# Attention stage: the blocks of queries of each head taken in the order 7, 0, 6, 1, 5, 2, 4, 3

### What does this kernel compute?

```
for blk in range(t // Q_BLOCK):
    q0 = blk * Q_BLOCK
    k_end = q0 + Q_BLOCK
    qb = q[:, q0:k_end]
    kb = k_sh[:, :k_end]
    vb = v_sh[:, :k_end]
    s = jnp.einsum('bqhd,bkhd->bhqk', qb, kb) * scale
    s = s.reshape(bsz, B_HEADS, 2, Q_BLOCK, k_end)
    s = jnp.where(allowed, s + bias[None, :, None], -jnp.inf)
    p = jax.nn.softmax(s, axis=-1)
    attn = p[:, :, 0] - lam_full * p[:, :, 1]
    o = jnp.einsum('bhqk,bkhe->bqhe', attn, vb)
    o = o * lax.rsqrt(jnp.mean(o * o, axis=-1, keepdims=True) + SUBLN_EPS)
    o = o * subln_g * (1.0 - lambda_init)
    outs.append(o)
```

### What does the change do?

The list of blocks of a head becomes 7, 0, 6, 1, 5, 2, 4, 3. Whatever was tied to block 0 or block 7 as the first or last of a head is tied to `FIRST` (7) and `LAST` (3). A pair of blocks that is loaded together is now p and 7-p, no longer 2p and 2p+1, so the queries are stored in pieces of 128 columns (high part, low part) where they were stored by 256, and the three transfers for each half of a pair are made of two runs for each partition: 1 KB (it was one run of 2 KB) and 512 B (one of 1 KB).

```
@@ class Queries
-        self.parts = [... .rearrange("p (b w n) -> p b w n", w=2, n=2 * P) for i in range(2)]
+        self.parts = [... .rearrange("p (b w n) -> p b w n", w=2, n=P) for i in range(2)]
...
-            ac.do.activation(self.parts[n % 2][:, :, 0, :], tiles(self.product.view(n), 2 * P), ACT.Copy, ...)
+            ac.do.activation(self.parts[n % 2][:, :, 0, :], tiles(self.product.view(n), P), ACT.Copy, ...)
...
@@ class Heads
+    ORDER = [b for pair in range(TT // 2) for b in (TT - 1 - pair, pair)]
+    FIRST, LAST = ORDER[0], ORDER[-1]
...
-        self.blocks = [(h, b) for h in range(HEADS_B) for b in range(TT)]
+        self.blocks = [(h, b) for h in range(HEADS_B) for b in self.ORDER]
...
     def at(self, h, b):
-        return h * TT + b
+        return h * TT + self.ORDER.index(b)
...
@@ fetch_queries
-            self.k.mm(("scored", h2, 2 * p2 + 1, 1))
+            self.k.mm(("scored", h2, p2, 1))
-        store = self.proj.q_store[h][:, pair * HALF:(pair + 1) * HALF].rearrange("p (w n) -> p w n", w=2)
+        store = self.proj.q_store[h].rearrange("p (b w n) -> p b w n", w=2, n=P)[:, pair:TT - pair:TT - 1 - 2 * pair]
...
-                sp.do.dma_start(self.q_in_f32[i % 2][other, s, w], store[own, 1 - w])
+                sp.do.dma_start(self.q_in_f32[i % 2][other, s, :, w], store[own, :, 1 - w])
...
@@ scores_pe
-        at = slice((b % 2) * P, (b % 2 + 1) * P)
+        right = int(b >= TT // 2)
...
-                    done = pe.do.matmul(unit[:, c0:min(c0 + HALF, n)], q[:, s, w, at],
+                    done = pe.do.matmul(unit[:, c0:min(c0 + HALF, n)], q[:, s, right, w],
...
@@ give_back_pe, weigh_ac, weigh_ve, give_back_ve, fetch_head
-        TT - 1
+        self.LAST
@@ weigh_ve, scores_po
-        b == 0
+        b == self.FIRST
```

More of the change, by code:

```diff
@@ L3198, in __init__ @@
         flat = proj.k.x_t.rearrange("p j n -> p (j n)").bitcast(F32R)
-        self.parts = [flat[:, i * 2 * T:(i + 1) * 2 * T].rearrange("p (b w n) -> p b w n", w=2, n=2 * P) for i in range(2)]
+        self.parts = [flat[:, i * 2 * T:(i + 1) * 2 * T].rearrange("p (b w n) -> p b w n", w=2, n=P) for i in range(2)]
     def sync(self, sp):
@@ L3228, in scalar @@
                 ac.wait_ge(*proj.q_stored[n % 2](n - 2))
-            ac.do.activation(self.parts[n % 2][:, :, 0, :], tiles(self.product.view(n), 2 * P), ACT.Copy, scale=HEAD ** -0.5).then_inc(
+            ac.do.activation(self.parts[n % 2][:, :, 0, :], tiles(self.product.view(n), P), ACT.Copy, scale=HEAD ** -0.5).then_inc(
                 *proj.query_high.mark(n))
@@ L3236, in vector @@
             ve.wait_ge(*proj.query_high(n))
-            ve.do.scalar_tensor_tensor(out=self.parts[n % 2][:, :, 1, :], in0=tiles(self.product.view(n), 2 * P), scalar=HEAD ** -0.5,
+            ve.do.scalar_tensor_tensor(out=self.parts[n % 2][:, :, 1, :], in0=tiles(self.product.view(n), P), scalar=HEAD ** -0.5,
                                        in1=self.parts[n % 2][:, :, 0, :], op0=ALU.mult, op1=ALU.subtract).then_inc(
@@ L3258, in __init__ @@
         q_at = [k.area((14 + i) * T, T) for i in range(2)]
-        self.q_in_f32, self.q = ([v.rearrange("p (s w n) -> p s w n", s=2, w=2) for v in at]
+        self.q_in_f32, self.q = ([v.rearrange("p (s b w n) -> p s b w n", s=2, b=2, w=2) for v in at]
                                  for at in (q_at, [v.bitcast(F32R) for v in q_at]))
@@ L3309, in fetch_head @@
         if h >= 2:
-            sp.wait_ge(*self.score.done((h - 2, TT - 1, 1)))
+            sp.wait_ge(*self.score.done((h - 2, self.LAST, 1)))
         sp.do.dma_start(self.bias[i], window).then_inc(*self.window_in[i].mark(h))
@@ L3314, in fetch_head @@
         if h >= 2:
-            sp.wait_ge(*k.mm(("weighed", h - 2, TT - 1)))
+            sp.wait_ge(*k.mm(("weighed", h - 2, self.LAST)))
         sp.do.dma_start(self.v[i], self.proj.v_store[h]).then_inc(*self.v_in[i].mark(h))
@@ L3323, in fetch_queries @@
             h2, p2 = divmod(i - 2, TT // 2)
-            sp.wait_ge(*self.k.mm(("scored", h2, 2 * p2 + 1, 1)))
-        store = self.proj.q_store[h][:, pair * HALF:(pair + 1) * HALF].rearrange("p (w n) -> p w n", w=2)
+            sp.wait_ge(*self.k.mm(("scored", h2, p2, 1)))
+        store = self.proj.q_store[h].rearrange("p (b w n) -> p b w n", w=2, n=P)[:, pair:TT - pair:TT - 1 - 2 * pair]
         for s in range(2):
@@ L3329, in fetch_queries @@
             for w in range(2):
-                sp.do.dma_start(self.q_in_f32[i % 2][other, s, w], store[own, 1 - w]).then_inc(*self.q_in[i % 2].mark((i, s, w)))
+                sp.do.dma_start(self.q_in_f32[i % 2][other, s, :, w], store[own, :, 1 - w]).then_inc(*self.q_in[i % 2].mark((i, s, w)))
     def tensor(self, pe):
@@ L3375, in give_back_pe @@
     def give_back_pe(self, pe, h, b):
-        if b < TT - 1:
+        if b != self.LAST:
             return
@@ L3415, in weigh_ac @@
             *self.on_scalar.mark(("square", h, b)))
-        if b == TT - 1:
+        if b == self.LAST:
             ac.wait_ge(*self.on_vector(("inverse", h)))
@@ L3469, in weigh_ve @@
         ve.wait_ge(*k.mm(("weighed", h, b)))
-        if h >= 2 and b == 0:
+        if h >= 2 and b == self.FIRST:
             ve.wait_ge(*k.mm(("o_turned", h - 2)))
@@ L3499, in scores_po @@
     def scores_po(self, po, h, b):
-        if b == 0:
+        if b == self.FIRST:
             po.wait_ge(*self.window_in[h % 2](h))
```

### What did one profiled run look like?

How to read it: one execution, slowest core, us unless ns; L and a number is a source line. 1 busy time by engine, 2 the same in 40 slices (tenths; PEclk the granted TensorE clock), 3 DMA queues, 4 the chain that set the end, 5 groups by cost and what they waited for, 6 DMA issues and landing times.

```text
span 3911.9 us, 58873 instructions
## 1 busy us (share of the span) xinstructions
PE 3525.2 (90%) x25622; PEld 2927.8 (75%) x25622; DVE 1663.2 (43%) x2587; ACT 1474.1 (38%) x2478; POOL 926.2 (24%) x424
## 2 busy tenths in 40 slices
PE   6998898999689999689999999999677879999997
PEld 5687777777488888567888888788566668888885
DVE  3624445552367777563111114411677551112125
ACT  4624344553454644334121122521566342212123
POOL 4220244344000000234222223421000433222222
PEclk9998899999799999899999999999888989999998
DMA  5110223453411110222111112323422322111112
GB/s 178 54 49 22 81 86 114 139 161 117 147 41 57 35 67 14 104 81 70 49 49 49 49 49 78 122 86 117 127 81 71 129 65 70 49 49 49 49 60 86
DMA packets 145825, 308.11 MB, mean 79 GB/s; under 512 B 14072, under 2 KB 71672, under 8 KB 144416
## 3 DMA queue, kind: packets, MB, share of 16 engines
q1 hardware_dynamic: 145568, 304.35, 24.3%
HBM read 253.93 MB, written 55.09 MB: 79 GB/s over the span
## 4 chain that ended last, share of the span: by engine, by line
PE 73%; DVE 15%; ACT 9%; issue 2%; POOL 1%; DMA 1%; SPq 0%; DVEq 0%; ACTq 0%
PE psum L480 60%; PE psum L2455 3%; DVE arena_float L3447 2%; DVE rena_float L523 1%; PE psum L2365 1%; PE psum L2572 1%; PE psum L3371 1%; ACT arena_float L2328 1%; PE psum L3350 1%; DVE tmp L2981 1%; ACT x_t L709 1%; DVE reset L523 1%; ACT arena_float L3399 1%; DVE arena_float L3464 1%; PE psum L2258 1%
## 5 line engine op out<-in xcount | busy, mean ns | idle before, releaser
L480 PE MATMUL psum<-arena_float32r,arena_float32r 128*128 128x512 f32 x11328 | 2633.6, 394 | 82.1 <-POOL arena_float32r L419 36.8
L480 PEld LDWEIGHTS psum<-arena_float32r,arena_float32r 128*128 128x128 f32 x11328 | 2147.7, 190 | 555.8 <-POOL arena_float32r L419 40.4
L419 POOL TENSOR_TENSOR arena_float32r<-rena_float,arena_float32r 128x1024 fp32r<-128x1024 f32 x340 | 831.5, 2449 | 1681.1 <-ACT arena_float32r L412 1680.8
L412 ACT CAST arena_float32r<-rena_float 128x1024 fp32r<-128x1024 f32 x340 | 354.8, 1047 | 575.3 <-DMA rena_float<-in_w_down 299.1
L2981 DVE TENSOR_TENSOR tmp<-tmp 128x512 f32<-128x512 f32 x128 | 104.6, 849 | 510.1 <-ACT tmp L2968 510.1
L2455 PE MATMUL psum<-rena_float,rena_float 64*64 64x64 f32 x7168 | 225.9, 220 | 24.0 <-DVE rena_float L2507 12.7
L2968 ACT ACTIVATE tmp<-psum 128x512 f32<-128x512 f32 x128 | 71.4, 597 | 465.8 <-PE psum L480 465.8
L2455 PEld LDWEIGHTS psum<-rena_float,rena_float 64*64 64x64 f32 x7168 | 216.6, 135 | 32.9 <-DVE rena_float L2507 15.1
L3029 DVE TENSOR_TENSOR x_t<-x_t,psum 128x1024 f32<-128x1024 f32 (+1 forms) x64 | 61.1, 954 | 389.4 <-PE psum L480 389.4
L2850 POOL TENSOR_TENSOR arena_float32r<-x_t,arena_float32r 128x512 fp32r<-128x512 f32 x8 | 12.6, 1572 | 661.8 <-ACT arena_float32r L2844 661.8
L1834 DVE SCALAR_TENSOR_TENSOR rena_float<-x_t,vec,rena_float 128x511 f32<-128x511 f32 (+1 forms) x96 | 99.2, 1048 | 92.9 <-ACT rena_float L1827 92.9
(11 more groups left out here) (343 smaller groups left out, 3234.7 us busy)
## 6 DMA issues: line engine op xcount, KB each, us to landing
rena_float<-in_w_up SPq DMA_DIRECT2D x80, 512.0 KB, 3.5
rena_float<-in_w_down SPq DMA_DIRECT2D x80, 512.0 KB, 3.5
rena_float<-in_w_in SPq DMA_DIRECT2D x32, 512.0 KB, 3.5
rena_float<-in_w_kv SPq DMA_DIRECT2D x24, 512.0 KB, 3.5
x_t<-in_x_t SPq DMA_DIRECT2D x32, 256.0 KB, 5.9
rena_float<-in_w_out SPq DMA_DIRECT2D x16, 512.0 KB, 3.4
rena_float<-in_w_ple_gate SPq DMA_DIRECT2D x16, 512.0 KB, 3.5
rena_float<-in_w_r SPq DMA_DIRECT2D x16, 512.0 KB, 4.0
```

The costliest lines, as they stand in the source:

```text
L412: ac.do.copy(self.split(i)[0], self.whole(i)).then_inc(*self.high.mark(i))
L419: po.do.tensor_tensor(low, self.whole(i), high, ALU.subtract).then_inc(*self.low.mark(i))
L480: done = pe.do.matmul(out[:, half(h if self.h is None else n % 2)], part[:, kk, cols], x[:, kk, half(h)], start=first, stop=kk == self.kt ...
```

### How long did it take before?

| what | value |
|---|---|
| median of 3 runs | 3914.16 us (3913.95 to 3923.16) |
| the profiled execution, its time and its span | 3913.66 us, 3911.9 us |
| busy share of the span: PE, PEld, DVE, ACT, POOL | 90%, 75%, 43%, 38%, 24% |
| attention steps, from the first score matmul to the last | 2753.0 to 3023.3 us |
| stretch 2760 to 3030 us: PE, DVE, ACT busy | 196.32, 206.87, 172.35 of 270 us |
| the same stretch: granted TensorE clock, DMA share | 0.88, 0.30 |

### Did it help?

Change in run time: +0.96%.

The changed kernel takes 3956.77 us (median of 4 runs, 3948.8 to 3960.79) against 3914.46 us for the kernel before: a ratio of 1.0096, 95% interval 1.0077 to 1.0115. The medians are 42.3 us apart; by the ratio it is slower by some 38 us. The profiled execution took 3948.8 us, the fastest of the four, with a span of 3947.0 us, 35.1 us over the span before.

What follows compares the result with a forecast made beforehand. The prediction took VectorE to pace the attention stage, with only its idle time able to move. Its terms, -15 + 13 + 4 - 3 - 3 = -4 us, gave 3910 us, with 3897 to 3924 us holding it 8 times in 10.

Steps and rivals of the forecast that it cites:

- VectorE sets the pace, and only its idle time can move.: Attention stage, 35.4 us a head: VectorE is busiest, no instruction is added or removed, so only its idle time changes.
- I take back about 15 us: Attention stage: alternation evens out VectorE's waits for weighed output, 22.6 us in 22 waits, and recovers about 15 us.
- The strongest rival: Weighed-output waits move behind long copies, only 5 us won, 3924 us or more; chance 0.22 for slower by over 0.3%.
- Small new waits for the next long scores, "some 4 us": Attention stage: where a long block's copy and weighing gate the next long scores, small new waits add some 4 us.
- The turn of a head, +13 us for the square.: Step 2 of the next head: VectorE's variance waits longer for ScalarE's square, about 1.8 us per turn, 13 in all.
- The transpose of the finished head stays a wait: At a head's closing: the wait for the transpose of its finished output stays, with no term in the sum.
- The ends, -6 us.: Stage ends: draining 512 keys, not 1,024, saves an estimated 3 us; a long first block hides late queries, counted 3.
- Storage and shorter transfers cost nothing.: Query transfers: their smaller runs are hidden by the fetch two pairs ahead, with no term in the sum.

### Why was the prediction wrong?

The prediction was 3910 us, within 3897 to 3924; the changed kernel took 3956.77 us, a ratio of 1.0096 (1.0077 to 1.0115).

**The cause.** ScalarE's program order puts, in every step, the two exponentials of block i ahead of the copy of the transposed map of block i-2. An order that alternates long and short makes blocks i and i-2 both long in every other step. The copy of up to 1,024 keys then stands behind exponentials of up to 1,024; TensorE idles until the copy is done, then weighs the long block (multiplies it by the values), and only behind that computes the next long scores, and VectorE, which sets the pace, waits for both. With the copy alone moved ahead of the exponentials, the alternating order takes 3903.01 us, a ratio of 0.9952 (0.9937 to 0.9967), and VectorE's wait for the weighed output is 2.4 us in place of 37.9. With the same move in rising order the kernel takes 3904.56 us, ratio 0.9968 (0.9955 to 0.9981), the same within the measurement. So it is not the alternation by itself, but alternation that puts a long copy behind long exponentials, because its period is the pipeline's own distance of two steps. The order 7, 6, 0, 1, 5, 4, 2, 3, in which blocks two steps apart are of unlike length, took 3913.97 us, ratio 0.9991 (0.9979 to 1.0003).

**VectorE sets the pace, and only its idle time can move.** Right. Its busy time per head is 27.0 us against 26.9, and its five waits in this stage (for the weighed output, scores, square, transposes of the finished head and exponentials) grew from 54.6 to 89.2 us, by 34.6 us. The stage, from its first score matmul to the last transposes of a finished head, grew by 33.2 us (286.2 to 319.4). The 35.4 us given for a head before was one of the longer ones; five heads took 34.8 us each.

**"I take back about 15 us" of the waits for weighed output: the step that failed.** They rose by 13.8 us, 24.1 to 37.9. The prediction compared what TensorE and VectorE do in one step and stopped there. TensorE's weighing starts after ScalarE's copy, and the copy after the exponentials; that third engine's order was left out of this term, though the next term used it for the square. With the copy out of the way the term is about right: between the rising and the alternating order, both with the copy first, this wait falls by 12.8 us (15.2 to 2.4) and the stage by 5.4 us (273.9 to 268.5). The strongest rival that the prediction named (the waits move behind the long copies) had the right mechanism, with 3924 us or more, and was given too little weight: it assumed that some of the waits would still be won, when they grew.

**Small new waits for the next long scores, "some 4 us".** Right in kind, too small. The waits for scores rose by 10.2 us (7.8 to 18.0) although one of 4.9 us went; without that one they rose by 15.1. Those for exponentials rose by 3.2. The waits for scores are the tail of the same chain, since TensorE takes the next scores only after the late weighing: with the copy first they are 4.9 us.

**The turn of a head, +13 us for the square.** When a head is finished, its variance waits for ScalarE's last square, which now stands behind longer exponentials and a longer copy. Right: 4.0 to 17.6 us, +13.6. It was a second cost, apart from the late weighing.

**"The transpose of the finished head stays a wait", at no change.** It fell by 6.2 us. Before, these transposes waited for ScalarE's copy (29.6 us of TensorE's idle time in seven turns); in the changed kernel short blocks stand in that step and they wait for VectorE alone. They also ran more of the time at the high clock, 11.0 us in all against 14.7. With the short block first in each pair the square's wait went down to 3.7 us, but the transposes' rose to 20.3 us, and the kernel took 3943.86 us (1.0073, interval 1.0056 to 1.0090). With two long and two short in turn both were low, 3.8 and 13.3 us. So each wait at the turn follows the blocks whose exponentials and copy ScalarE has in that step.

**The ends, -6 us.** Right in sign, with -3.6 us by an estimate. The drain of 3 us was given without its working. From the first score matmul to the first closing of a head (the transposes of its output) the kernel before took 47.2 us, the changed one 57.3; between the last two closings 30.7 and 26.2. Together the two ends hold the work of two heads and grew by 5.6 us, where two heads in the middle grew by 9.2: 3.6 us less. TensorE's one wait of 4.4 us for queries in the stretch from 2760 us is gone, and with it VectorE's of 4.9 us for scores.

**Storage and shorter transfers cost nothing.** Right: with the storage alone the kernel takes 3919.06 us, ratio 0.9997 (0.9987 to 1.0007).

**TensorE's clock** had no term, and should have had one. In the changed kernel TensorE idled for 2.11 us in one step in which a short block is scored, and the stretch behind it was granted 0.50, that is 1.2 GHz (window, us, busy us of PE, PEld, DVE, ACT, POOL, granted clock, DMA share, GB/s):

```profile
2935.00:2936.10 1.10, 0.00 (x0) 0.00 (x0) 0.92 (x6) 1.10 (x4) 0.00 (x0) 0.99 0.24 78
2936.10:2939.50 3.40, 3.32 (x17) 3.35 (x17) 1.00 (x1) 1.69 (x7) 0.00 (x0) 0.50 0.39 113
```

The 14 weighing matmuls of block 6 (896 keys) took 3.09 us there and 1.73 us at the high level (granted 1.00, 2.4 GHz). Not every such gap was followed by the low clock. Of the eight heads' weighings of block 6 three took 1.73 us, though TensorE had idled for 2.5 us before each, and the other five took 2.17 to 3.09. One of the three, with the gap ahead of it:

```profile
2858.56 0.41 PE L3367 MATMUL psum<-const,arena_float 128*128 128x128 f32 x2 [2.50 <-DVE small L3467]
2858.81 1.73 PE L3377 MATMUL psum<-ena_float,arena_float 128*128 128x128 f32 x14
```

What decides between them these runs do not show. Over the stage the mean granted clock hardly moved (0.89 before over 2760 to 3040 us, 0.87 after over 2760 to 3065 us), but the slow stretches moved onto the weighing: its matmuls went from 284 to 322 ns in the mean, 78.6 to 94.3 us in all, while the transposes of the finished head went from 14.7 us in all to 11.0. With TensorE kept busy in those gaps by thrown-away matmuls the granted clock was 0.97, the weighing took 74.6 us in all, and the kernel took 3939.56 us (1.0045, interval 1.0030 to 1.0060). So 20 of the 38 us by the ratios, give or take 9, and 14 of 33 us by the length of the stage (319.4 to 305.3) can be had back by keeping the clock up. This is not yet the clock's share of the loss, since the same filling was not tried in the kernel before. With the copy first the gap ahead of the weighing goes too (0.16 us in place of 2.11 in one such step), and the weighing takes 78.3 us in all, as before.

The Trainium skill, "TensorE: Matmul & The Clock Gate", section "Loop structure matters more than you think", shows a loop in which VectorE's copy of a result out of PSUM does not break TensorE's warmth and the next matmuls follow immediately. In this trace, with ScalarE's copy, they could not follow: the next transposes needed the one PSUM slot that the copy empties, and the weighing needed the copied map. TensorE waited 2.11 us, and 0.50 was granted next.

### What carries over to other kernels?

Before reordering work items in a software pipeline, write down for each engine which items meet in one step, and in which order. A pattern of long and short items whose period equals the distance between two stages on one engine puts long behind long there. On an engine that works in program order, try the work that other engines wait for (here the copy of two blocks back) ahead of the work that nobody needs yet; it was worth 0.3% in the rising order and 1.4% in the alternating one. Then judge a change of order by one sum, the waits of the engine that sets the pace, and check it against the length of the stage, not only against the time of the whole kernel.

### What was not expected of the hardware?

The mean granted clock of a stage, 0.89 against 0.87, said little: where the slow stretches fall said more. The same 14 matmuls took 3.09 or 1.73 us, and a gap of 2.5 us ahead of them was followed by the fast time in three heads. Giving TensorE 2.84 us of thrown-away work in a step with a gap of some 2 us made the kernel about 20 us faster by the ratios.
